# Second mixing of two decoder blocks: moved scans, GELU, table load, value copies and rescaling; the next FFN's first panels by chunks

### What is the reference?

```python
def second_block(x, ...):
    h = rmsnorm_2(x, norm1_g[l])
    proj = h @ w_in[l]
    xa, ya, sq, sk, sv, dq, dk, dv = jnp.split(proj, split_at, axis=-1)
    xa = causal_dwconv(xa, conv_a_w[l], conv_a_b[l])
    out_a = rg_lru(xa, ...) * jax.nn.gelu(ya)          # rg_lru: h_t = a_t h_(t-1) + u_t
    out_b = stick_breaking(to_heads(sq, SB_HEADS), to_heads(sk, SB_HEADS), to_heads(sv, SB_HEADS))
    out_c = diff_attention(...)                        # (softmax(q1 k1) - lam softmax(q2 k2)) v, then rmsnorm
    mixed = jnp.concatenate([out_a, out_b, out_c], axis=-1)
    x = x + mixed @ w_out[l]
    h2 = rmsnorm_2(x, norm2_g[l])
    u = causal_dwconv(h2 @ w_ff_up[l], conv_ff_w[l], conv_ff_b[l])
    gate, val = jnp.split(u, 2, axis=-1)
    x = x + (jax.nn.silu(gate) * val) @ w_ff_down[l]
...
```

### What does the change do?

The four scans move from ahead of the second pair's logits into the first four rounds, and the rescaling of H, which had its places there, moves into the stick-breaking stage. The GELU's Tanh is done in two halves, and its last product behind the loop. Two copies of turned values and a table load (the Sqrt of a constant) change places on ScalarE. The counts of chunks change; five more come ahead of the first round. At the next FFN the first two panels go chunk by chunk together, from the moment that the fifth output row block is added, in place of six chunks of each and then two of each; and the squares of its norm have four buffers in place of two. L1 moves to other bytes, since the scans now run while it is in use.

```diff
@@ -88,12 +88,12 @@
 DF_PAIRS = len(DF_UNITS) // 2
 
 
-DF_UPTO = [3, 11, 21, 27, 34, 42, 52, 57, 61]
+DF_UPTO = [8, 16, 25, 31, 37, 44, 53, 58, 62]
 DF_BETWEEN = 2
 BESIDE_DF = [("ya", c) for c in range(4)] + [("sv", c) for c in range(2)] + [("sqk", c) for c in range(4)]
 
 
-SB_UPTO = {"start": 2, "logits0": 16, "tails0": 17, "tails1": 21, "out0": 26, "logits1": 40, "tails2": 42, "tails3": 46, "out1": 48}
+SB_UPTO = {"start": 2, "logits0": 18, "tails0": 19, "tails1": 22, "out0": 26, "logits1": 42, "tails2": 43, "tails3": 46, "out1": 48}
 
 
 EXT = [META + P * (b + 1) for b in range(QB)]
@@ -203,7 +203,7 @@
         rq2 = again(r_q, q0)
         XA = place(rq2, "XA", [P, 4, T + 3])
         YA = place(rq2, "YA", [P, 4, T])
-        L = [place(again(r_q, q0), "L0", [P, 2, 2, T]), place(again(r_a, a0 + 4 * 4 * T), "L1", [P, 2, 2, T])]
+        L = [place(again(r_q, q0), "L0", [P, 2, 2, T]), place(again(r_a, a0 + 4 * 8 * T), "L1", [P, 2, 2, T])]
 
         r_x = region(4 * KC * N)
         x0 = r_x[0]
@@ -347,7 +347,7 @@
         lam_sum, cl_exp = sem("lam_sum"), sem("cl_exp")
         xc_ready, rg_done, rg_tanh = sem("xc_ready"), sem("rg_done"), sem("rg_tanh")
         lru_a, lru_q, lru_root = sem("lru_a"), sem("lru_q"), sem("lru_root")
-        xc_base, scanned = sem("xc_base"), sem("scanned")
+        xc_base = sem("xc_base")
         v2_turned, v2_ready = sem("v2_turned"), sem("v2_ready")
         gelu_sq, gelu_in, gelu_t = sem("gelu_sq"), sem("gelu_in"), sem("gelu_t")
         outa_ready = sem("outa_ready")
@@ -558,7 +558,7 @@
             for c in range(KC):
                 pool.wait_ge(sq_ready["n2"], c + 1)
                 pool.wait_ge(ss_added["n2"], c + 2)
-                nc.gpsimd.tensor_tensor(SS[:], SS[:], SQT[:, c % 2], ALU.add).then_inc(ss_added["n2"], 1)
+                nc.gpsimd.tensor_tensor(SS[:], SS[:], T1[:, c % 4], ALU.add).then_inc(ss_added["n2"], 1)
             splits(FIRST["gv0"] + 2, FIRST["ed2"], twice=2)
             splits(FIRST["ed2"], PANELS, GROUPS[2][1], twice=2)
 
@@ -611,12 +611,20 @@
                     for who in ("act", "dve"):
                         pe.wait_ge(freed[who], LETGO[name][who])
 
-            def stage(name, rhs, ready, late=0, sums=None, then=None, kc=KC, **kw):
+            def stage(name, rhs, ready, late=0, sums=None, then=None, together=False, kc=KC, **kw):
 
                 enter(name)
                 first = 0
                 prev = ORDER[ORDER.index(name) - 1]
                 fresh = name in FOUR_DEEP and prev not in FOUR_DEEP and OWNER[prev] == OWNER[name]
+                if together:
+                    for k in range(kc):
+                        for p in range(2):
+                            panel(name, p, p, rhs, ready, kc=kc, ks=[k], owner="here")
+                    sums()
+                    for p in range(2, SLOTS):
+                        panel(name, p, p, rhs, ready, kc=kc)
+                    first = SLOTS
                 if late:
                     early, rest = range(kc - late), range(kc - late, kc)
                     for p in range(2):
@@ -904,9 +912,11 @@
             df_scores(0)
             turn_values(0)
             panel("dv", 1, 1, b_t, n1, ks=halves()[1])
+            done = projection_chunks(3)
+            df_scores(1)
+            done = projection_chunks(5)
+            turn_values(1)
             done = projection_chunks(DF_UPTO[0])
-            turn_values(1)
-            df_scores(1)
             for d in range(1, DF_PAIRS + 1):
                 df_turn(2 * d - 2)
                 df_turn(2 * d - 1)
@@ -915,9 +925,10 @@
                 done = projection_chunks(done + DF_BETWEEN)
                 df_out(2 * d - 2)
                 df_out(2 * d - 1)
+                if d in (DF_PAIRS - 2, DF_PAIRS - 1):
+                    done = projection_chunks(DF_UPTO[d] - 2)
+                    turn_values(2 + d - (DF_PAIRS - 2))
                 done = projection_chunks(DF_UPTO[d])
-                if d in (DF_PAIRS - 2, DF_PAIRS - 1):
-                    turn_values(2 + d - (DF_PAIRS - 2))
 
             def turn_out(c):
                 pe.wait_ge(oc_ready, c + 1)
@@ -969,7 +980,10 @@
                         for k in range(2):
                             last_rows(1, b, k)
             for g, (c0, n) in enumerate(GROUPS):
-                stage(f"gv{g}", b_t, (b_lo, B_USE["n2"]), late=2 if g == 0 else 0, sums=lambda: late_sum("n2"))
+                if g == 0:
+                    pe.wait_ge(freed["dve"], LETGO["wo2b"]["dve"])
+                    pe.wait_ge(wo2_free, 5)
+                stage(f"gv{g}", b_t, (b_lo, B_USE["n2"]), together=g == 0, sums=lambda: late_sum("n2"))
                 stage(f"ed{g}", a_t, (a_lo, A_USE[f"ff{g}"]), late=1, kc=n)
 
             pe.wait_ge(ss_added["fin2"], KC + 2)
@@ -1276,19 +1290,20 @@
                 if d < DF_PAIRS:
                     df_exp_of(2 * d)
                     df_exp_of(2 * d + 1)
-                if d == DF_PAIRS - 1:
-                    go(small[:, 33:34], eps_t[:], ACT.Sqrt)
+                if d >= DF_PAIRS - 1:
+                    values(3 + d - DF_PAIRS)
                 df_turned_copy(2 * d - 2)
                 df_turned_copy(2 * d - 1)
+                if d == DF_PAIRS:
+                    go(small[:, 33:34], eps_t[:], ACT.Sqrt)
                 df_result(2 * d - 2)
                 df_result(2 * d - 1)
                 if d in (3, 5):
                     gelu_square(d // 2 - 1)
-                if d == 5:
-                    act.wait_ge(gelu_in, 2)
-                    go(GY[:], GY[:], ACT.Tanh, scale=GELU_C).then_inc(gelu_t, 1)
-                if d in (DF_PAIRS - 2, DF_PAIRS - 1):
-                    values(2 + d - (DF_PAIRS - 2))
+                if d in (5, 7):
+                    h = d // 2 - 2
+                    act.wait_ge(gelu_in, h + 1)
+                    go(GY[:, 2 * h:2 * h + 2], GY[:, 2 * h:2 * h + 2], ACT.Tanh, scale=GELU_C).then_inc(gelu_t, 1)
             act.wait_ge(oc_sq, len(DF_UNITS))
             go(small[:, 80:96], small[:, 64:80], ACT.Sqrt, bias=eps_t[:], scale=1.0 / 64).then_inc(oc_root, 1)
             act.wait_ge(outa_ready, 1)
@@ -1312,8 +1327,8 @@
                 else:
                     act.wait_ge(freed["dve"], LETGO["wo2b"]["dve"] + o - 5)
                 go(BH[:, o], H[:, o], ACT.Identity, bias=zero_t[:], scale=VEC[:, 0, V_N2 + o:V_N2 + o + 1]).then_inc(b_hi, 1)
-                act.wait_ge(ss_added["n2"], o + 1)
-                go(SQT[:, o % 2], H[:, o], ACT.Square).then_inc(sq_ready["n2"], 1)
+                act.wait_ge(ss_added["n2"], max(o - 1, 1))
+                go(T1[:, o % 4], H[:, o], ACT.Square).then_inc(sq_ready["n2"], 1)
             root("n2")
             for g, (c0, n) in enumerate(GROUPS):
                 name = f"gv{g}"
@@ -1755,12 +1770,7 @@
             settled()
             df_logits(0)
             df_logits(1)
-            scan(0)
-            scan(1)
             scaled("dv", 1, VT2[:, 1])
-            scan(2)
-            nc.vector.tensor_tensor_scan(XC[:, 3], RP[:, 3], IP[:, 3], 0.0, ALU.mult, ALU.add).then_inc(scanned, 1)
-            dve.wait_ge(scanned, 1)
 
             def beside(i):
 
@@ -1786,16 +1796,13 @@
                 while out_of < DF_UPTO[d - 1] // KC:
                     beside(out_of)
                     out_of += 1
-                if d <= 6:
-                    rescale(d - 1)
-                if d in (1, 3):
-                    rescale(6 + d // 2)
+                if d <= 4:
+                    scan(d - 1)
                 if d in (4, 6):
                     gelu_inner(d // 2 - 2)
-                if d == 7:
-                    dve.wait_ge(gelu_t, 1)
-                    step(stt(out=GY[:], in0=GY[:], scalar=1.0, in1=YA[:], op0=ALU.add, op1=ALU.mult))
-                    settled()
+            dve.wait_ge(gelu_t, 2)
+            step(stt(out=GY[:], in0=GY[:], scalar=1.0, in1=YA[:], op0=ALU.add, op1=ALU.mult))
+            settled()
             stt(out=XC[:], in0=XC[:], scalar=0.5, in1=GY[:], op0=ALU.mult, op1=ALU.mult).then_inc(outa_ready, 1)
             beside(out_of)
             out_of += 1
@@ -1822,6 +1829,9 @@
             for c in range(2):
                 sb_mask(2 * c)
                 sb_mask(2 * c + 1)
+                for i in range(4 * c, 4 * c + 4):
+                    rescale(i)
+                settled()
                 mixed_rows(4 * c)
                 mixed_rows(4 * c + 1)
                 sb_softplus(2 * c)
```

### What does the profiler show before the change?

How to read it: one execution, slowest core, us unless ns; L and a number is a source line. 1 busy time by engine, 2 the same in 40 slices (tenths; PEclk the granted TensorE clock), 3 DMA queues, 4 the chain that set the end, 5 groups by cost and what they waited for, 6 DMA issues and landing times.

```text
span 1640.5 us, 23264 instructions
## 1 busy us (share of the span) xinstructions
PE 1574.5 (96%) x7899; PEld 1304.3 (80%) x7899; DVE 820.2 (50%) x1149; ACT 389.1 (24%) x768; POOL 925.3 (56%) x545
## 2 busy tenths in 40 slices
PE   4999999999999999999999999978999999999998
PEld 3769999987777888888888888756766887888886
DVE  6157860134335165542343246789433773674575
ACT  4121120033324012210010014445353320120122
POOL 4545555534443667666666666633336765666663
PEclk9999999999999999999999999989999999999999
DMA  4323333322222433333333323311121333333322
GB/s 160 91 67 79 89 87 83 88 65 65 64 64 63 148 103 90 103 90 103 90 102 90 102 84 96 90 52 52 52 65 52 103 96 91 95 100 92 103 77 90
DMA packets 267028, 142.59 MB, mean 87 GB/s; under 512 B 6381, under 2 KB 263685, under 8 KB 266837
## 3 DMA queue, kind: packets, MB, share of 16 engines
q1 hardware_dynamic: 264757, 139.23, 29.4%
q10 hardware_dynamic: 2208, 2.49, 0.4%
HBM read 137.38 MB, written 4.19 MB: 86 GB/s over the span
## 4 chain that ended last, share of the span: by engine, by line
PE 85%; DVE 8%; ACT 3%; issue 2%; DMA 0%; DVEq 0%; ACTq 0%; SPq 0%
PE PS L600 65%; PE PS L598 11%; PE PS L845 1%; PE PS L757 1%; PE PS L738 1%; DVE CT L1502 1%; PE PS L691 1%; PE PS L933 1%; PE PS L748 1%; ACT T L1327 1%; PE PS L663 1%; DVE T L1862 1%; DVE L L1664 1%; DVE AL L1532 0%; DVE PS L1858 0%
## 5 line engine op out<-in xcount | busy, mean ns | idle before, releaser
L534 POOL TENSOR_SCALAR WH<-RAW 128x1024 fp32r<-128x1024 f32 (+1 forms) x259 | 280.4, 1083 | 668.7 <-DMA RAW<-in_w_in_dram 316.0
L536 POOL TENSOR_TENSOR WL<-RAW,WH 128x1024 fp32r<-128x1024 f32 (+1 forms) x259 | 629.8, 2432 | 21.6
L600 PE MATMUL PS<-BH,WH 128*128 128x512 f32 x928 | 368.5, 397 | 3.8 <-issue 3.8
L600 PE MATMUL PS<-BL,WH 128*128 128x512 f32 x928 | 363.2, 391 | 0.0
L600 PE MATMUL PS<-BH,WL 128*128 128x512 f32 x928 | 363.0, 391 | 0.0
L600 PEld LDWEIGHTS PS<-BH,WH 128*128 128x128 f32 x928 | 175.7, 189 | 45.5 <-issue 9.4
L600 PE MATMUL PS<-AH,WH 128*128 128x512 f32 x528 | 206.8, 392 | 3.9 <-DVE AL L1532 2.1
L600 PE MATMUL PS<-AL,WH 128*128 128x512 f32 x528 | 205.8, 390 | 1.8 <-DVE AL L1532 1.4
L600 PEld LDWEIGHTS PS<-BH,WL 128*128 128x128 f32 x928 | 175.7, 189 | 37.6 <-issue 1.7
L600 PE MATMUL PS<-AH,WL 128*128 128x512 f32 x528 | 205.5, 389 | 0.0
L600 PEld LDWEIGHTS PS<-BL,WH 128*128 128x128 f32 x928 | 175.3, 189 | 37.1
(11 more groups left out here) (297 smaller groups left out, 1934.3 us busy)
## 6 DMA issues: line engine op xcount, KB each, us to landing
RAW<-in_w_in_dram SPq DMA_DIRECT2D x89, 512.0 KB, 3.6
RAW<-in_w_ff_up_dram SPq DMA_DIRECT2D x44, 512.0 KB, 3.7
RAW<-in_w_gate_dram SPq DMA_DIRECT2D x22, 512.0 KB, 3.7
RAW<-in_w_up_dram SPq DMA_DIRECT2D x22, 512.0 KB, 3.7
RAW<-in_w_down_dram SPq DMA_DIRECT2D x16, 512.0 KB, 3.9
RAW<-in_w_ff_down_dram SPq DMA_DIRECT2D x16, 512.0 KB, 4.0
RAW<-in_w_out_dram SPq DMA_DIRECT2D x10, 512.0 KB, 4.0
RAW<-in_w_conv_out_dram SPq DMA_DIRECT2D x8, 512.0 KB, 4.0
```

The costliest lines, as they stand in the source:

```text
L534: nc.gpsimd.tensor_scalar(WH[:, slot, 0:kc], RAW[:, slot, 0:kc], 1.0, 1.0, ALU.mult, ALU.mult).then_inc(w_hi, 1)
L536: nc.gpsimd.tensor_tensor(WL[:, slot, 0:kc], RAW[:, slot, 0:kc], WH[:, slot, 0:kc].bitcast(F32), ALU.subtract).then_inc(w_ready, 1)
L600: last = mm(bank_of(name, i)[0:rows], w[:, w_at, k, 0:rows], a[:, k, :], start=st, stop=sp_)
```

### How fast was the old version?

| | |
|---|---|
| median of 3 runs | 1643.52 us (1643.33 to 1644.4) |
| profiled execution | 1642.29 us, span 1640.5 us, granted TensorE clock 0.991 |
| TensorE busy | 1574.5 us (96%) |
| VectorE busy | 820.2 us (50%) |
| ScalarE busy | 389.1 us (24%) |
| GpSimd busy | 925.3 us (56%) |

### Faster or slower?

The kernel now needs 1.6% less time.

The changed kernel took 1618.74 us (median of 4 runs, 1614.49 to 1621.25) against 1643.96 us: ratio 0.9842, 95% interval 0.9818 to 0.9865. It is 25.2 us faster, more than the range of the forecast held. The profiled execution took 1617.82 us, span 1616.1 us, 24.4 us less than before.

A forecast was written before the change was run, and what follows sets the result against it. TensorE, busy 96% of the span, sets the end, so only its idle time and slow stretches can be won. 9.5 + 6.5 + 1.5 + 0.5 - 3 = 15 us of 1643.5: 1629 us, range 1621 to 1638.

The forecast's parts named there:

- the start of the difference attention: First window, TensorE short of work: moved scans, second pair's logits going ahead and five more chunks give about 9.5 us.
- the rounds behind it: Rounds after the first: four chunks fewer and scans where VectorE is busy, against eight rescalings taken out; charged 3 us.
- the orders on ScalarE: Copies of turned probabilities: split Tanh and later table load save about 5 of 5.9 us, plus slow clock; 6.5 summed.
- the tails: Wait of 1.9 us before the tails: two more chunks there hide about 1.5 us.
- the next FFN: TensorE starts earlier, but third panel's weights wait for GpSimd's additions: at most 1 of 3.8 us, 0.5 summed.
- The strongest way to no gain: VectorE-bound rounds: scans stretch, TensorE idles at slow clock, about 1645 us; within 0.2% at 0.03, slower at 0.03.

### Why was the prediction wrong?

The forecast was 1629 us, 15 us faster, within 1621 to 1638; the kernel took 1618.74 us, 25.2 us faster. The direction and every place of the gain were right. The sizes were not. By landmarks (the moment at which TensorE reaches the same instruction in the two traces, corrected for the chunks done) the start of the difference attention gave 9.8 us, where 9.5 were forecast; the rounds behind it took 1.5 back (forecast 3); the orders on ScalarE gave 10.9 in the last rounds (forecast 6.5), the tails 2.0 (forecast 1.5) and the next FFN 3.1 (forecast at most 1).

**The main cause: VectorE and ScalarE no longer hold TensorE up in the difference attention, which won 19.3 of the 24.4 us of the profiled spans.** With the four scans alone put back ahead of the second pair's logits the kernel took 1627.67 us, 8.9 us more, and TensorE waited 7.4 us for the first combined logits. With ScalarE's Tanh, table load and value copies (and TensorE's turning of those values) put back in their old order it took 1629.59 us, 10.9 us more. At the first stick-breaking logits, the end of the difference attention, these two kernels are 7.3 and 12.0 us later than the changed one: together the 19.3 us. That leaves nothing over for the rescalings and the counts of chunks by themselves; whether the scans would fit into the rounds with the rescalings still there, no run shows.

**The start of the difference attention (forecast 9.5 us) was right**, 9.8 us at round 2, but half of that is only lent. The forecast let five more chunks of other projections fill the start as a part of that gain, and charged their lack in the rounds behind it. With the old counts of chunks and the old order of TensorE there, but the scans moved, 4.8 us were won at round 2, so 5.0 of the 9.8 hang on the chunks and that order; at round 4 the two kernels are 0.9 us apart, and this one took 1618.54 us, the same as the changed one. What lasts is the scans': with them alone put back, nothing of the 6.5 us won at round 4 is left. The chunks move idle time from the start to the rounds behind it.

**The charge of 3 us for the rounds behind it was too high, and it missed one cause.** It was put down to four chunks fewer and to scans in rounds that VectorE already fills. At round 4 3.3 us had gone back, but only 1.5 at round 6. What the chunks lose there is what they won at the start, less 0.9 us. The scans do lengthen the rounds: the kernel that has them ahead of the logits again made up 2.7 us between round 2 and round 4. Against it stand the rescalings taken out of rounds 1 to 6, which no run puts back alone, and so the 1.5 us are not split between them. The strongest way to no gain, scans that stretch in every round, did not come: each took 1.22 us there, while the four took 8.7 us ahead of the logits in the kernel before. What did stretch is another row of VectorE, the biases made in round 3 of the changed kernel, beside a row of GpSimd's splitting:

```profile
1102.57 2.48 DVE L1667 TENSOR_SCALAR BIAS<-DIST 128x512 f32<-128x512 f32 x2
...
1102.02 2.41 POOL L536 TENSOR_TENSOR WL<-RAW,WH 128x1024 fp32r<-128x1024 f32 x1
```

The same two instructions took 0.75 us in round 3 of the kernel before and of the one with the old counts, where no splitting ran beside them. The changed kernel's wait of 1.7 us in that round, and the clock of 0.94 in its window, follow these 1.7 us; with the old counts neither is there.

**The step that failed most is the term of the orders on ScalarE, won from round 6 to round 8: forecast 6.5 us, measured 10.9.** The mechanism was right. In the kernel before, ScalarE stood 4.08 us for the Tanh's input from VectorE and loaded the table ahead of the copies that TensorE waited for:

```profile
1138.95 1.92 ACT L1289 ACTIVATE GY<-GY 128x2048 f32<-128x2048 f32 x1 [4.08 <-DVE GY L1702]
...
1155.72 1.28 ACT L1280 ACT_TABLE_LOAD   x1
```

The size was wrong. The forecast took 5 of the 5.9 us of waits for the copies of turned probabilities and 1 to 2 us of slow clock. It left out 1.6 us of waits for the value copies, which stand in the same view, and it took the slow clock too low. TensorE stood for 3.5 us at 1140 us of the span and for 2.4 us at 1155 us; after each, the rows of the kernel before show the granted clock near half for some matmuls:

```profile
1144.50:1149.00 4.50, 4.50 (x15) 3.54 (x15) 1.19 (x4) 1.06 (x6) 0.00 (x0) 0.62 0.00 0
1159.00:1163.00 4.00, 4.00 (x15) 3.25 (x15) 0.74 (x2) 0.97 (x4) 0.00 (x0) 0.61 0.01 4
```

At 0.62 and 0.61 the two stretches lose 0.38 x 4.5 and 0.39 x 4.0 us, 3.3 us together. So 5.9 + 1.6 + 3.3 = 10.8 us was the right term, and all of it could be read before. In each of these stretches some matmuls start 0.43 us apart and others of the same shape 0.23 us: a mean of 0.62 is a mix of the full clock and its half. The Trainium skill's page "TensorE: Matmul & The Clock Gate", in Part 1, names these as the two states to expect, 2.4 and 1.2 GHz, and ties them to how busy the engine has been; the trace agrees in that the drop follows each of the two waits.

**The next FFN was the other step that failed: forecast at most 1 us, measured 3.1.** The forecast held that GpSimd's eight additions (13.02 us before, 12.92 after) set the third panel, so that an earlier start of TensorE would turn into waiting. Half of that is right: the changed kernel now waits 1.8 us there for the panel's low part of the weights. But before, those weights were ready first. GpSimd's last row for them in the kernel before

```profile
1269.19 2.38 POOL L536 TENSOR_TENSOR WL<-RAW,WH 128x1024 fp32r<-128x1024 f32 x1
```

ends at 1271.57 us, and the third panel began at 1274.62: TensorE still had four chunks of the first two panels to do behind the norm's sum. These 3 us of slack could be won before GpSimd became the bound, and they were: in the changed kernel

```profile
1247.87 2.34 POOL L536 TENSOR_TENSOR WL<-RAW,WH 128x1024 fp32r<-128x1024 f32 x1
```

ends at 1250.21 us, and the third panel begins at 1250.26. With the old start alone put back the third panel was 3.2 us late and the kernel took 1622.77 us.

**The tails (forecast 1.5 us) were right**: the wait of 1.9 us ahead of them fell to 0.2, and 2.0 us were won. No run puts back the two more chunks ahead of the tails, or the rescalings that now stand there, so their part in it is not shown.

### What carries over to other kernels?

A wait of TensorE can cost more than its length: of 24.4 us won here 17.8 were waits and some 6.6 were work at the slow clock behind them, so sum the waits of every kind in the stretch and add what the windows behind them lose by their granted clock. Read that loss, and don't assume it. With the value copies alone put back, waits of 0.8 and 0.9 us left the clock at 1.00. The wait of 1.8 us ahead of the next FFN's third panel left it at 1.00 in the changed kernel; with the scans put back the same wait, of 1.9 us, was followed by 5 us at 0.66. Filling a wait with work from a later place wins nothing if that place is short of work too (the five chunks: no change in the time); taking the cause out of the waiting engine's path does (the scans: 8.9 us by the medians, 7.3 by the landmarks). Before an engine is called the bound at a point, compare when its product is ready with when it is used; the difference is what can still be won.

### What did the runs show of the hardware?

A row of VectorE that meets GpSimd's splitting of weights can wait for it. With the scans put back ahead of the logits, VectorE's and GpSimd's rows were:

```profile
1085.10 4.66 DVE L1729 TENSOR_TENSOR_SCAN XC<-RP,IP 128x512 f32<-128x512 f32 x2
...
1085.52 3.16 POOL L536 TENSOR_TENSOR WL<-RAW,WH 128x1024 fp32r<-128x1024 f32 x1
```

Of the two scans the first took 1.4 us and the second 3.3 us, ending at 1089.76 us, 1.1 us after GpSimd's row ended: nearly as long as a scan takes by itself (1.22 us where none was held up). GpSimd's row was longer too, 3.16 us where it takes 2.40 alone; it began while the first scan ran. The Trainium skill's page "SBUF — State Buffer", section "SBUF: two separate sides", says that VectorE and GpSimd share a pair of ports as a lock that one holds for a whole instruction while the other blocks, among others when VectorE reads two inputs from SBUF, as the scan does, and GpSimd reads from SBUF too. This trace agrees.

Whether rows meet is a matter of timing, and moving work changes it. The four scans were not held up in the changed kernel, but the biases of its round 3 were (2.48 us in place of 0.75), and so was the first combination of the second pair (1.67 us in place of 0.35).

Behind the landmark of the third FFN panel all eight kernels run the same code, yet the profiled executions took from 364.6 to 368.9 us for it. The spread is the granted clock's. The shortest, with the Tanh in one piece, and the longest, with the scans put back, have these windows:

```profile
1256.71:1621.30 364.59, 354.26 (x1576) 292.27 (x1576) 221.68 (x243) 76.29 (x104) 226.03 (x130) 1.00 0.31 94
1257.59:1626.50 368.91, 359.01 (x1576) 296.55 (x1576) 223.04 (x243) 76.30 (x104) 225.99 (x130) 0.98 0.31 93
```

The same 1576 matmuls keep TensorE busy for 354.26 us at 1.00 and for 359.01 us at 0.98. Why the clock falls more often in one execution than in another is not shown. Differences of 1 to 3 us between parts are therefore read from landmarks here and not from medians.
